# Four quarters at once and both column halves: re-tiling a delta-rule recurrence and a gated linear attention on TensorE

## The chip, the cores and the metric

The kernel runs on all 8 cores of one Trainium2 chip. Every core computes one block of 128 tokens of the output, from a copy of the sequence that ends with its block, so the cores do the same work and exchange nothing. The metric is the device time in microseconds of the slowest core. A core has TensorE (PE in the profile, its weight loads PEld), VectorE (DVE), ScalarE (ACT), GpSimd (POOL), and SyncE (SP), which here only issues DMAs.

## The reference, cut to what matters

The model has two layers. Layer 0 feeds two groups of heads, gated linear attention (GLA, 4 heads, keys of 64, values of 128) and RWKV-7 (8 heads of 64 by 64); layer 1 is sliding-window attention. The change touches the inner part of layer 0 only, in float32:

```python
def rwkv7_scan(r, decay, k, v, a_vec, b_vec):        # state S (v by k) per head
    def step(S, inp):
        sa = einsum('bhvk,bhk->bhv', S, a_t)
        S = S * w_t[..., None, :] + sa[..., None] * b_t[..., None, :] + v_t[..., None] * k_t[..., None, :]
        return S, einsum('bhvk,bhk->bhv', S, r_t)
def gla_chunked(q, k, v, g):                          # chunks of 64 tokens
    att = where(causal, einsum('bnihd,bnjhd->bnhij', q * exp(b - ref), k * exp(ref - b)), 0.0)
    o   = einsum('bnhij,bnjhv->bnihv', att, v) + einsum('bnihd,bnhdv->bnihv', q * exp(b), S_prev)
    S   = S * chunk_decay + k_decayed^T v
```

## The kernel before, in words

The 1024 tokens are 16 chunks of 64 (`C`). Only the last 256 tokens (4 chunks, `TAILS`) need outputs; the 12 chunks ahead of them only carry the state. Three functions come one after the other, each with a barrier at its end: `project0`, `invert_chunks` (line 850 on), `run_chunks` (line 1093 on), and after them `mix_and_out_project` and layer 1.

**Invert.** RWKV in chunk form needs, for every chunk and head, the inverse of a 64 by 64 triangular matrix. `invert_chunks` works two chunks at a time, 8 rounds for 16 chunks, an even chunk and an odd one (`STREAMS = 2`). Four pairs of heads lie on the partitions (`PAIRS`), one head in partitions 0 to 63, the other in 64 to 127, so a product of a pair is two 64x64 products on the diagonal quarters of the array (rows 0-63 with columns 0-63, rows 64-127 with columns 64-127). The stages of a round, each for both chunks, on TensorE in this order: `u0`, `a_prod` of the coming even chunk, `xt1`, `turn_a`, `u1`, `y`, `a_prod` of the coming odd chunk, `w`. `product` (line 893) issues them; `a_prod` and `y` have 128 moving columns, the others 64. `w` (line 932) alone uses all four quarters. Every float32 product shows as two MATMUL rows in the trace. ScalarE copies the results of `a_prod` (`keep_ab`), `xt1`, `turn_a` and `y` out of PSUM, VectorE does `keep_l` (of `a_prod`), `join` (of `u0` and `u1`), `set_x0` and the odd half of `w`'s result. `AB` and `L` have one buffer per stream.

**Run.** `run_chunks` walks over the 16 chunks in steps; every engine has its own ordered list of stages for a step (`stages(...)`), and semaphores tie the engines together. The recurrence of a step: `u(c)` on TensorE (8 products, weights `VS`, moving `WS`), `keep_u` on ScalarE, `state(c)` on TensorE (8 products of `KB` and `VU`), `state(c)` on VectorE (`VS` of the next chunk = decayed state + product), then `u(c+1)`. The 8 products contract over 128 partitions (values in the upper 64, state or U in the lower 64) and all write the lower 64 partitions:

```python
heads(BANK_U, low, lambda h: (WS[:, c, h, :], VS[c % 2][:, h]), "u_prod")
...
last = pe.matmul(PS[bank][rows, h * C:(h + 1) * C], *products(h), start=True, stop=True)
```

So only one column half of the array is in use. VectorE's `decay` scales the state with a copy of the decays (`GST`) that a DMA laid out beside it. GpSimd makes `KBG` (`decay_kb`, two instructions of 128x256), TensorE turns it (`turn_kb`), ScalarE copies it to `KB`. `keep_v` on ScalarE copies the values of the next chunk into `VS` and into `VU` (two instructions).

In the steps up to 5 TensorE also sums the GLA state tile by tile (`turn_gla_tile`, `sum_gla_pair`: products of 128 by 128 with 256 moving columns of which half is used); VectorE copies the turned tiles (`keep_gla_tile`), and TensorE waits for that before `sum_gla_first`, which in an even step stands ahead of `state`. Steps 6 to 9 do GLA for the 4 tail chunks: GpSimd writes K and Q of two heads into block-diagonal tiles (`stage_k`, `stage_q`), TensorE `attend_gla`, `turn_gla`, `products_gla` and `turn_gla_output`; `r_products` (steps 6, 8, 10, 11) prepare the RWKV outputs with a block-diagonal `RS`. On VectorE `norm_gla` stands ahead of `state` in a step, and `gate_gla` behind `decay`; `attend_gla` waits for the gate of two chunks before. From step 12 on TensorE multiplies the gated GLA outputs by the output weights (`project_gla`, 8 rows of 512 columns), and does `output`, which contracts over 128 partitions and alternates the column half from one product to the next.

Of the kernel before, what the change touches and what calls it, by code (L numbers as in the profile page):

```python
# [19 lines left out]
I32 = mybir.dt.int32  # L20
# [76 lines left out]
def trunk(nc, x, xres, w0t, wup, gkup, wout0, w1t, wv1, bv1, wout1, par, bout1, fnorm, ident_d, bdones_d,  # L97
          upward_d, scan_d, strict_d, own_d, joint_d, cos_d, sin_d, band_d, out):
    root = ExitStack()
    with root:  # L100
# [39 lines left out]
        with layer0:  # L140
# [33 lines left out]
            GST = sb("GST", [P, PAIRS, 2, NC], ctx=layer0)  # L174
            upward = sb("upward", [P, C], ctx=layer0)
            run_tables = [(GST[C:, :, h, :], G[h * C:(h + 1) * C]) for h in range(2)] + [(upward[:], upward_d)]
# [8 lines left out]
            with loop:  # L185
                run_chunks(nc, sb, sem, chain, loop, PS, A0, RT, BK, VT, QK, GV, G, GG, GST, WS, small, ident, upward, run_tables_in, SG,
                           MK[:], col("gla_norm"), WO0, ((WO0, wout0),), wo_in)
# [660 lines left out]
def invert_chunks(nc, sb, sem, ctx, PS, A0, BK, XB, WS, GK, GG, small, ident, strict, masks, joint_in, next_tables, next_tables_in):  # L848
# [18 lines left out]
    AB, X0, XT0, XT1, M0, M1 = (buf(n) for n in ("AB", "X0", "XT0", "XT1", "M0", "M1"))  # L867
    L, Y = ([sb(f"{n}I{u}", [P, PAIRS, 2, C], ctx=ctx) for u in both] for n in ("L", "Y"))
# [8 lines left out]
    def after(eng, name, n):  # L877

        if n > 0:
            eng.wait_ge(s[name], n)  # L880

# [4 lines left out]
    with nc.Block() as block:  # L886
# [6 lines left out]
        def _(pe):  # L893
# [6 lines left out]

            def a_prod(c):

                after(pe, "ab_kept", c - 1)
                after(pe, "l_kept", c - 1)
                product(BANK_A[c % 2], lambda q, rows: A0[rows, q, cols(c)], lambda q, rows: BK[rows, :, q, cols(c)], "a_prod", 2 * C)

            def u0(c):
# [3 lines left out]
                product(BANK_U[c % 2], lambda q, rows: AB[c % 2][rows, q], lambda q, rows: XT0[c % 2][rows, q], "u0_prod")  # L911
# [12 lines left out]
            def u1(c):  # L924
                after(pe, "xt1_kept", c + 1)
                product(BANK_U[c % 2], lambda q, rows: AB[c % 2][rows, q], lambda q, rows: XT1[c % 2][rows, q], "u1_prod")

            def y(c):
                after(pe, "l_kept", c + 1)
                after(pe, "at_kept", c + 1)  # L930
                product(BANK_Y[c % 2], lambda q, rows: XT1[c % 2][rows, q], lambda q, rows: L[c % 2][rows, q], "y_prod", 2 * C)

            def w(c):
# [4 lines left out]
                for q in range(PAIRS):  # L938
                    for i in range(2):
                        for h, rows in halves():  # L940
                            out_half = (h + i) % 2
                            dst = PS[BANK_W[h]][out_half * C:(out_half + 1) * C, (c % 2 * PAIRS + q) * C:(c % 2 * PAIRS + q + 1) * C]
                            last = pe.matmul(dst, Y[c % 2][rows, q, out_half], M1[c % 2][rows, q], start=True, stop=True)
                if c % 2:
                    last.then_inc(s["w_prod"], 1)

            for c in both:
                a_prod(c)
# [1239 lines left out]
```

## Time and profile before

| what | value |
|---|---|
| median of 3 runs | 553.16 us (552.24 to 554.4) |
| the profiled execution | 553.16 us, span 551.4 us on core 7 |
| spans of the 8 cores | 548.8 to 551.4 us, granted clock 0.985 to 0.992 |
| busy, share of the span | PE 92%, PEld 77%, DVE 63%, ACT 50%, POOL 19% |
| invert stage | 279.4 to 350.1 us |
| run stage | 350.1 to 442.3 us |

Busy time of an engine is the time in which at least one of its instructions is under way. Matmuls overlap in the pipeline, so the cadence of a group is read from the starts of consecutive groups, not from the duration of one.

### The profile page before, as it was taken

The numbers are of one execution on the slowest core, as the hardware profiler recorded it, in microseconds if no ns is written. First come the engines' busy times: TensorE is split into PE (matmuls) and PEld (weight loads), VectorE is DVE, ScalarE is ACT, GpSimd is POOL, SyncE is SP. The second block draws the span as 40 slices with busy tenths as digits, with TensorE's granted clock in tenths as the row PEclk, the third lists the DMA queues.
The fourth block names the chain that finished last, engine by engine and source line by source line (L and its number), as shares of the span: only waits on it lengthen the run. The fifth ranks groups of instructions, "written<-read, shape, count | busy, mean of one in ns | idle before, by whom it ended". The sixth has DMA issues, their size and how long they took to land. (4 is left out here: it accounts for less than half of the span.)

```text
span 551.4 us, 12490 instructions; the slowest of 8 cores (548.8 to 551.4 us)
## 1 busy us (share of the span) xinstructions
PE 508.6 (92%) x5216; PEld 425.4 (77%) x5216; DVE 349.1 (63%) x694; ACT 273.1 (50%) x505; POOL 103.9 (19%) x99
## 2 busy tenths in 40 slices
PE   0989987999999999999989999899999998999995
PEld 0889765778787788888879999788887653888883
DVE  1654738694966699999846675455664267484462
ACT  3856946677858253721154545557554241213332
POOL 1401000000003331431300000542412000633601
PEclk9999989899999999999999999999999999999998
DMA  7801121222113321221000000440000079477300
GB/s 217 303 4 51 31 73 38 77 77 60 56 41 81 108 78 38 77 77 49 1 6 5 5 4 5 154 156 1 1 1 2 1 209 324 120 217 259 131 1 38
DMA packets 11975, 43.84 MB, mean 80 GB/s; under 512 B 2480, under 2 KB 3600, under 8 KB 11408
## 3 DMA queue, kind: packets, MB, share of 16 engines
q1 hardware_dynamic: 11920, 43.05, 25.3%
q8 instruction: 41, 0.67, 0.5%
q14 instruction: 14, 0.11, 0.1%
HBM read 42.49 MB, written 0.52 MB: 78 GB/s over the span
## 5 line engine op out<-in xcount | busy, mean ns | idle before, releaser
L239 PE MATMUL ps<-HNH,WH 128*128 128x512 f32 (+2 forms) x208 | 69.8, 355 | 6.5 <-ACT VQ L565 6.5
L239 PE MATMUL ps<-HNL,WH 128*128 128x512 f32 (+2 forms) x208 | 68.5, 348 | 0.0
L230 PE MATMUL ps<-HNH,WH 128*128 128x512 f32 (+2 forms) x176 | 62.4, 355 | 0.0
L230 PE MATMUL ps<-HNH,WL 128*128 128x512 f32 (+2 forms) x176 | 61.2, 348 | 0.0
L230 PE MATMUL ps<-HNL,WH 128*128 128x512 f32 (+2 forms) x176 | 61.2, 348 | 0.0
L239 PEld LDWEIGHTS ps<-HNH,WH 128*128 128x128 f32 x208 | 40.8, 196 | 16.4 <-issue 10.9
L239 PEld LDWEIGHTS ps<-HNL,WH 128*128 128x128 f32 x208 | 40.9, 196 | 4.6
L242 PE MATMUL ps<-HNH,WL 128*128 128x512 f32 (+2 forms) x208 | 40.3, 336 | 0.0
L1482 ACT ACTIVATE VU<-ps 64x512 f32<-64x512 f32 x32 | 18.8, 586 | 39.7 <-PE ps L1239 39.7
L230 PEld LDWEIGHTS ps<-HNH,WH 128*128 128x128 f32 x176 | 33.8, 192 | 5.9 <-issue 2.0
L1186 POOL TENSOR_TENSOR KBG<-BK,G 128x256 f32<-128x256 f32 x30 | 18.4, 633 | 103.6 <-POOLq L886 82.7
L230 PEld LDWEIGHTS ps<-HNL,WH 128*128 128x128 f32 x176 | 33.7, 191 | 4.2
L230 PEld LDWEIGHTS ps<-HNH,WL 128*128 128x128 f32 x176 | 33.7, 192 | 3.9
L242 PEld LDWEIGHTS ps<-HNH,WL 128*128 128x128 f32 x208 | 32.9, 189 | 4.1
L1407 DVE TENSOR_TENSOR VS<-VQ,ps 64x512 f32<-64x512 f32 x15 | 10.4, 691 | 31.7 <-PE ps L1239 31.7
L366 POOL TENSOR_TENSOR WL<-WR,WH 128x1024 fp32r<-128x1024 f32 x8 | 20.4, 2546 | 45.0 <-PE ps L230 39.4
L563 ACT ACTIVATE RAW<-ps,par 128x512 f32<-128x512 f32 (+1 forms) x22 | 14.2, 647 | 25.3 <-PE ps L230 25.3
L384 PE MATMUL ps<-ident,BK 128*128 128x128 f32 x64 | 10.8, 317 | 16.6 <-DVE BK L671 16.2
L366 POOL TENSOR_TENSOR WL<-SG,WH 128x1024 fp32r<-128x1024 f32 x1 | 2.4, 2380 | 123.2 <-PE ps L230 123.2
L818 DVE TENSOR_TENSOR VQ<-VQ 128x480 f32<-128x480 f32 (+14 forms) x30 | 23.8, 794 | 1.0
L384 PEld LDWEIGHTS ps<-ident,BK 128*128 128x128 f32 x64 | 8.1, 159 | 18.6 <-issue 13.8
L1797 POOL CAST WO1H<-BK 128x1024 fp32r<-128x1024 f32 x8 | 8.5, 1063 | 72.5 <-POOLq L1565 54.4
(312 smaller groups left out, 1215.7 us busy)
## 6 DMA issues: line engine op xcount, KB each, us to landing
WR<-in_w0t SPq DMA_DIRECT2D x15, 512.0 KB, 3.8
GV<-in_w1t SPq DMA_DIRECT2D x10, 512.0 KB, 5.5
BK<-in_x SPq DMA_DIRECT2D x8, 512.0 KB, 13.2
A<-in_w0t SPq DMA_DIRECT2D x8, 512.0 KB, 3.8
WO<-in_wout SPq DMA_DIRECT2D x1, 4096.0 KB, 16.6
BK<-in_wout SPq DMA_DIRECT2D x1, 4096.0 KB, 23.3
W1B<-in_w1t SPq DMA_DIRECT2D x8, 512.0 KB, 5.8
RAW<-in_w0t SPq DMA_DIRECT2D x6, 512.0 KB, 3.8
```

Of the source, the lines that this page charges most:

```text
L230: last = pe.matmul(out, a, b, start=(k == 0 and i == 0), stop=(k == n - 1 and i == 2))
L239: pe.matmul(out, ah, b, start=(k == 0 and i == 0), stop=False)
L242: last = pe.matmul(out, lows(k)[0], highs(k)[1], start=False, stop=(k == n - 1))
L366: ins = pool.tensor_tensor(WL[:, n % 2], landing(n), WH[:, n % 3].bitcast(F), ALU.subtract)
L384: last = pe.transpose(PS[4 + g % 4][:, j * P:(j + 1) * P], XR[:, 2 * i + j, k * P:(k + 1) * P], ident[:])
L563: act.activation(RAW[:, n % 2, c0 + 1:c0 + 1 + width], bank[:, 0:width], ACT.Copy, scale=mu)
L818: link(dve.tensor_tensor(step[:, :, :, 0:r], step[:, :, :, 0:r], x[:, :, :, r:r + 1].to_broadcast([P, 2, NC, r]), ALU.mult))
L1186: ins = pool.tensor_tensor(KBG[d % 2][:, :, i, :], BK[:, i, :, cols(d)], G[:, :, d:d + 1].to_broadcast([P, PAIRS, C]), ALU.mult)
L1407: dve.tensor_tensor(VS[(c + 1) % 2][low], SD, by_head(BANK_S, low), ALU.add).then_inc(s["s_kept"], 1)
L1482: act.activation(dst, src, ACT.Copy).then_inc(s[done], 1)
L1797: pool.tensor_copy(high[:, k, :], raw[:, k, :]).then_inc(wo1_split, 1)
```

## The change

It does five things. (1) In the invert stage `a_prod` and `y` of the even and the odd chunk are issued together by `pair_product`: the even chunk on the diagonal quarters, the odd one on the antidiagonal quarters, so its result lands in the other partition half. The copies of the odd chunk (`keep_ab`, `keep_l`, `keep_y`) move it back, in two instructions of 64 partitions each in place of one. `AB` and `L` get four buffers, and the order of the stages changes: `u0` of the coming chunks and `join(coming, 0)` go to the end of a round, `keep_l` and `keep_ab` of the coming chunks ahead of `join(now, 1)` and `keep_y`. (2) In the run stage heads of even number write one column half and heads of odd number the other; so `keep_u`, `state`, `decay` become two instructions of 64x256 where one of 64x512 stood, `keep_v` stays at two instructions that each fill both tiles, `decay_kb` becomes four 64-partition instructions where two of 128 stood, and the `GST` copy and its two DMAs go. (3) `sum_gla_pair` becomes four products of 64 weight columns and 128 moving columns per tile, alternating the column half. (4) GLA of the tail works per head on diagonal quarters from `QK` itself, so the block-diagonal tiles and GpSimd's staging go; K is turned in `attend_gla`. (5) `r_products` has twice as many products of half the moving columns, and `stage_r` writes into `RF`, which replaces `RS` and `shift_r`.

```diff
+            def pair_product(banks, lhs, rhs, done, c, n):
+                for q in range(PAIRS):
+                    for u in both:
+                        for h, rows in halves():
+                            last = pe.matmul(PS[banks[u]][sides[(h + u) % 2], q * n:(q + 1) * n], lhs(c + u, q, rows), rhs(c + u, q, rows),
+                                             start=True, stop=True)
+                        if q == PAIRS - 1:
+                            last.then_inc(s[done], 1)
-                for stage, chunks in ((u0, now), (a_prod, coming[:1]), (xt1, now), (turn_a, now), (u1, now), (y, now),
-                                      (a_prod, coming[1:]), (w, now)):
+                for stage, chunks in ((xt1, now), (turn_a, now), (a_prod, coming[:1]), (u1, now), (y, now[:1]), (u0, coming), (w, now)):
...
 # VectorE's order in a round of the invert stage
-                for c in now:
-                    join(c, 0)
                 if r:
                     keep_w_odd(r - 1)
                 for c in coming:
                     set_x0(c)
+                for c in coming:
+                    keep_l(c)
                 for c in now:
                     join(c, 1)
                 for c in coming:
-                    keep_l(c)
+                    join(c, 0)
...
-                after(act, "u1_prod", c - 1)
+                after(act, "u1_prod", c - 3)
-                act.activation(AB[c % 2][:], a[:, :, 1], ACT.Copy).then_inc(s["ab_kept"], 1)
+                for dst, src in moved(c):
+                    ins = act.activation(AB[c % 4][dst], a[src, :, 1], ACT.Copy)
+                ins.then_inc(s["ab_kept"], 1)
...
 # run stage
-                for i in range(2):
-                    ins = pool.tensor_tensor(KBG[d % 2][:, :, i, :], BK[:, i, :, cols(d)],
-                                             G[:, :, d:d + 1].to_broadcast([P, PAIRS, C]), ALU.mult)
+                for e, rows in halves():
+                    for i in range(2):
+                        at_half = i if e else 1 - i
+                        ins = pool.tensor_tensor(KBG[d % 2][rows, :, at_half, :], BK[rows, i, :, cols(d)],
+                                                 G[rows, :, d:d + 1].to_broadcast([C, PAIRS, C]), ALU.mult)
...
-                    last = pe.matmul(PS[bank][rows, h * C:(h + 1) * C], *products(h), start=True, stop=True)
+                    last = pe.matmul(PS[bank][half_rows[h % 2], h // 2 * C:(h // 2 + 1) * C], *products(h), start=True, stop=True)
...
-                return pe.matmul(PS[BANK_GS[q]][:, 0:2 * P], KTOK[i % 2][:, q * P:(q + 1) * P],
-                                 VTOK[i % 2][:, 2 * q * P:2 * (q + 1) * P], start=(i == 0), stop=(i == TILES - 1))
+                for e, rows in halves():
+                    h = 2 * q + e
+                    last = pe.matmul(PS[BANK_GS[q]][rows, 0:P], KTOK[i % 2][:, h * C:(h + 1) * C],
+                                     VTOK[i % 2][:, h * P:(h + 1) * P], start=(i == 0), stop=(i == TILES - 1))
...
-                dve.tensor_tensor(SD, VS[c % 2][low], GST[low, ...], ALU.mult).then_inc(s["decayed"], 1)
+                for e, rows in halves():
+                    ins = dve.tensor_tensor(SD[rows], of_parity(VS[c % 2][rows], e), G[rows, :, c:c + 1].to_broadcast([C, PAIRS, C]), ALU.mult)
+                ins.then_inc(s["decayed"], 1)
...
-                dve.tensor_tensor(VS[(c + 1) % 2][low], SD, by_head(BANK_S, low), ALU.add).then_inc(s["s_kept"], 1)
+                for e, rows in halves():
+                    ins = dve.tensor_tensor(of_parity(VS[(c + 1) % 2][rows], e), SD[rows], by_pair(BANK_S, rows), ALU.add)
+                ins.then_inc(s["s_kept"], 1)
...
-                keep(VU[c % 2][low], by_head(BANK_U, low), "u_kept")
+                for e, rows in halves():
+                    ins = act.activation(of_parity(VU[c % 2][rows], e), by_pair(BANK_U, rows), ACT.Copy)
+                ins.then_inc(s["u_kept"], 1)
```

## Rows read from the trace of the kernel before

**Rows 1.** Windows: busy us (instructions) per engine, granted clock, DMA share.

```profile
279.40:350.10 70.70, 66.91 (x2048) 65.82 (x2048) 42.07 (x104) 35.27 (x80) 0.00 (x0) 1.00 0.02 5
```

**Rows 2.** Timeline of TensorE in the invert stage: start, us, engine, line.

```profile
285.07 1.13 PE L898 MATMUL ps<-M0I,X0I 64*64 64x64 f32 x32
...
290.42 1.20 PE L943 MATMUL ps<-M1I,YI 64*64 64x64 f32 x62
291.42 1.13 PE L898 MATMUL ps<-XT0I,ABI 64*64 64x64 f32 x32
292.35 1.07 PE L898 MATMUL ps<-BK,A 64*64 64x128 f32 x16
293.23 1.13 PE L898 MATMUL ps<-M0I,X0I 64*64 64x64 f32 x32
...
296.03 1.95 PE L898 MATMUL ps<-LI,XT1I 64*64 64x128 f32 x32
```

**Rows 3.** Timeline of ScalarE and VectorE in that stage, and VectorE's decay suffix by line.

```profile
290.34 0.76 ACT L1049 ACTIVATE ABI<-ps 128x256 f32<-128x256 f32 x2
290.85 0.81 DVE L977 TENSOR_TENSOR LI<-ps,MK 128x256 f32<-128x256 f32 x2 [2.31 <-ACT ABI L1049]
...
295.79 0.91 DVE L987 COPY_PREDICATED M1I<-MK,ps 128x256 f32<-128x256 int32 x2
...
L1002 DVE TENSOR_TENSOR small<-small,GG 128x2 f32<-128x2 f32 x11 | 1.8, 164 | 0.4
```

**Rows 4.** Timeline of TensorE in the last `output`, products of alternating column half.

```profile
440.67 0.32 PE L1265 MATMUL ps<-WS,VU 128*64 128x64 f32 x4
...
440.90 0.32 PE L1265 MATMUL ps<-WS,VU 128*64 128x64 f32 x4
```

**Rows 5.** Timeline of the run stage, steps 2 to 6.

```profile
362.08 1.15 PE L1239 MATMUL ps<-VS,WS 128*64 128x64 f32 x16
...
363.26 0.59 ACT L1482 ACTIVATE VU<-ps 64x512 f32<-64x512 f32 x1 [1.85 <-PE ps L1239]
...
364.17 1.15 PE L1239 MATMUL ps<-VU,KB 128*64 128x64 f32 x16
...
365.78 0.69 DVE L1407 TENSOR_TENSOR VS<-VQ,ps 64x512 f32<-64x512 f32 x1 [2.57 <-PE ps L1239]
...
369.87 1.13 PE L1302 MATMUL ps<-VTOK,KTOK 128*128 128x256 f32 x4
...
370.84 0.38 PE L1294 MATMUL ps<-ident,VQ 128*128 128x128 f32 x2
...
371.59 1.15 PE L1239 MATMUL ps<-VS,WS 128*64 128x64 f32 x16
...
380.34 1.12 PE L1239 MATMUL ps<-VS,WS 128*64 128x64 f32 x16
```

**Rows 6.** Three lines by source: durations ns min/median/max, first and last start.

```profile
L1399 DVE TENSOR_TENSOR VQ<-VS,GST x15: 687/689/975, 351.0 to 429.3; 64x512 f32<-64x512 f32 x15
L1444 DVE TENSOR_SCALAR KTOK<-KTOK,small x8: 273/390/1398, 394.9 to 418.4; 128x128 f32<-128x128 f32 x8
L1186 POOL TENSOR_TENSOR KBG<-BK,G x30: 612/620/954, 350.2 to 415.3; 128x256 f32<-128x256 f32 x30
```

**Rows 7.** Timeline of the run stage, tail steps: `r_products`, step 9, steps 11 and 12.

```profile
397.30 1.58 PE L1364 MATMUL ps<-RS,BK 128*64 128x128 f32 x16
398.81 0.66 PE L1318 MATMUL ps<-VQ,GKS 128*128 128x64 f32 x4
399.40 1.15 PE L1239 MATMUL ps<-VS,WS 128*64 128x64 f32 x16
...
406.02 0.63 PE L1318 MATMUL ps<-VQ,GKS 128*128 128x64 f32 x4 [0.67 <-DVE SG L1451]
...
416.77 1.12 PE L1239 MATMUL ps<-VS,WS 128*64 128x64 f32 x16
...
420.65 3.67 PE L1376 MATMUL ps<-WO,SG 128*128 128x512 f32 x8 [0.41 <-DVE SG L1451]
```

More of the change, by code:

```diff
@@ L942, in w @@
                             dst = PS[BANK_W[h]][out_half * C:(out_half + 1) * C, (c % 2 * PAIRS + q) * C:(c % 2 * PAIRS + q + 1) * C]
-                            last = pe.matmul(dst, Y[c % 2][rows, q, out_half], M1[c % 2][rows, q], start=True, stop=True)
+                            last = pe.matmul(dst, Y[c % 2][rows, q, 1 - i], M1[c % 2][rows, q], start=True, stop=True)
                 if c % 2:
                     last.then_inc(s["w_prod"], 1)
+            a_prod(0)
             for c in both:
-                a_prod(c)
+                u0(c)
             for r in range(ROUNDS):
@@ L1017, in _ @@
                 keep_l(c)
+            for c in both:
+                join(c, 0)
             for r in range(ROUNDS):
@@ L1085, in _, with run_chunks @@
                         stage(c)
+                for c in coming:
+                    keep_ab(c)
                 for c in now:
                     keep_y(c)
-                for c in coming:
-                    keep_ab(c)
             keep_w_even(ROUNDS - 1)
-def run_chunks(nc, sb, sem, chain, ctx, PS, A0, RT, BK, VT, QK, GV, G, GG, GST, WS, small, ident, upward, tables_in, SG, GS, gla_norm,
+def run_chunks(nc, sb, sem, chain, ctx, PS, A0, RT, BK, VT, QK, GV, G, GG, WS, small, ident, upward, tables_in, SG, GS, gla_norm,
                W, loads, loads_in):
@@ L1361, in r_products @@
                 after(pe, "ar_kept", j)
-                for i, rows in halves():
-                    for q in R4:
-                        last = pe.matmul(PS[BANK_R][rows, q * P:(q + 1) * P], BK[:, i, q, tail_cols(j)],
-                                         RS[j % 2][:, q].rearrange("p h t -> p (h t)"), start=True, stop=True)
+                for h in R8:
+                    for i in range(2):
+                        rows = half_rows[i if h % 2 else 1 - i]
+                        last = pe.matmul(PS[BANK_R][rows, h * C:(h + 1) * C], BK[:, i, h // 2, tail_cols(j)], RF[j][:, h],
+                                         start=True, stop=True)
                 last.then_inc(s["r_prod"], 1)
@@ L1416, in keep_gla_state @@
                 for q in R2:
-                    for h, rows in halves():
-                        ins = dve.tensor_copy(GS[rows, q], PS[BANK_GS[q]][rows, h * P:(h + 1) * P])
+                    ins = dve.tensor_copy(GS[:, q], PS[BANK_GS[q]][:, 0:P])
                 ins.then_inc(s["gs_set"], 1)
@@ L1485, in keep_u @@
                 after(act, "u_prod", c + 1)
-                keep(VU[c % 2][low], by_head(BANK_U, low), "u_kept")
+                for e, rows in halves():
+                    ins = act.activation(of_parity(VU[c % 2][rows], e), by_pair(BANK_U, rows), ACT.Copy)
+                ins.then_inc(s["u_kept"], 1)
             def keep_v(d):
```

185 lines of the change are left out of this document (86 added, 99 removed).

## The prediction

> **What bounds the kernel now.** I read the table of stages by windows first. In the invert stage TensorE is busy 66.9 of 70.7 us at full granted clock, VectorE 42.1 and ScalarE 35.3 [rows 1]. So TensorE sets its pace. The timeline says the same of a round: the starts of one product group follow the end of the last, and `xt1` of round 0 and of round 1 start 8.16 us apart [rows 2]. In the run stage a step from one `u` to the next took 4.57 us on average over steps 2 to 5 (362.08 to 380.34) [rows 5]. `state(c)` on VectorE had ended at 366.47 in a step whose successor began when the turning of the GLA tile was through; the same one step later: `u` at 371.59 follows the turn that began at 370.84 [rows 5]. TensorE again, though the chain of the recurrence is close behind: `u` 1.15, `keep_u` 0.59, `state` 1.15, VectorE 0.69, and four hand-overs of about 0.03, 3.7 us in all [rows 5]. That is the floor under the step if only other work is taken off.
>
> **Prices of packing.** The cadence is start to start over the number of rows. Same column half each time, 128 weight rows: `u` to its successor, 1.15 less the overlap of the last row, 16 rows, about 67 ns each [rows 5]. Alternating column halves, same shape: the two rows shown are 0.23 us apart and hold 4 records each, with one group of 4 of the sister product between, so 8 records in 0.23 us, 29 ns each [rows 4]. Two diagonal quarters: 32 records of 64 columns in 0.93 us, 29 ns; 32 of 128 columns in 1.74 us (`y`, 1.95 less the tail of 0.2), 54 ns. Four quarters: `w`, 62 records in 1.00 us, 16 ns [rows 2]. The chip thus does what the change wants of it, in shapes already in this kernel. Not shown: four quarters with 128 columns. Bounds 54 ns (no gain) and 27 ns (half); I take 27, as `w` stands to the two-quarter products.
>
> **Invert stage.** On TensorE `a_prod` and `y` go from 1.74 each to 0.87 per round: 8.16 becomes 6.4 to 6.5. But copies out of PSUM now stand in a loop. Time 0 is the start of `xt1(now)`. `xt1` and `turn_a` take 0.93 each, the `a_prod` pair 0.87, its result is there at 3.0. `keep_ab`: one copy of 0.38 for the even chunk, two for the odd one (rows show the time of an instruction to follow its columns, not its partitions: the 64x512 of L1482 takes 0.59 and so does the 128x512), so 4.1. `keep_l` of the odd chunk waits for that: two VectorE instructions at 0.42 and 0.34 behind each other, 4.9. Only then comes `join(now, 1)`, 0.91 for two [rows 3], first one done at 5.35. `u0(coming)` waits for it, while TensorE was through `u1` and `y` at 4.55: a stall of 0.8. Then 0.93 for `u0`, 1.06 for `w`, and the next `xt1` at 7.35. `keep_y` (y at 4.75, one copy 0.6 and two more) is done at 6.3, just in time for the odd chunk of `w`. So 7.35 for 8.16, seven periods: -5.7. VectorE is now in the loop, so its extras cost: the suffix chain, 1.8 busy and 0.4 of waits [rows 3], minus 0.7 of slack, delays `keep_w_odd` and `turn_a`, +1.5, and two GLA decays +0.5. The first round waits for a longer `keep_ab` and `keep_l`: +0.7. Sum of the stage **-3.0**. Bounds: -11.5 if the loop doesn't bind, 0 if every hand-over costs more.
>
> The Trainium skill, TensorEngine Tiling (Array Packing), section PSUM Bottleneck, warns of just this: tiling speeds TensorE up but not the evacuation of PSUM, which may become the bottleneck. The rule of halved column work alone would give -11.5 here, that page's warning the smaller figure; the rows favour the warning, as the copies of a 64-partition half cost as much as whole ones.
>
> **Run stage, the recurrence.** `u` and `state` issue in 0.47 instead of 1.07, results after 0.66 instead of 1.15. `keep_u` becomes two copies of 256 columns: 0.38 each, ends overlapping a little, 0.72 for 0.59. `state` on VectorE 0.75 for 0.69, `decay` 0.75 for 0.69. Chain: 0.66 + 0.72 + 0.66 + 0.75 + 0.12 = 2.9 us for 3.7. `sum_gla`: four rows of 256 columns took 0.97 (369.87 to 370.84); eight rows of 128 in alternating halves take 0.44 (bounds 0.44 and 0.9). TensorE in an odd step: 0.47 + two turnings 1.02 + 0.47 + 0.44 + tile turn 0.75 = 3.15; in an even one 2.7.
>
> Two things eat at it. First VectorE: `keep_gla_tile` (1.02) comes behind `state` and `decay`, and an even step has `sum_gla_first` ahead of `state`. Second GpSimd: `decay_kb` is four instructions of 0.62 where two stood, 2.5 us per step, and no step is as long as two of them any more. Where the two engines met before, `decay` went from 0.687 to 0.975, and the scaling in `norm_gla` from 0.27 to 1.4; GpSimd's own instruction from 0.61 to 0.95 [rows 6]. In the new order `decay` nearly always runs while GpSimd does. I add 0.25 to each of its two instructions, 0.5 in all (bounds 0 and 2 x 0.62). Then the tile is kept 2.0 us into an even step, `state` follows it, the step is 3.7 us; an odd one 3.4. Steps 1 to 5: 3.4, 3.7, 3.4, 3.7 and 2.9 (the last has no tile), 17.2 for 22.9. Step 0 gains nothing, since the first `decay_kb` takes 2.5 instead of 1.25 and TensorE waits for it, about balancing the shorter products (+0.1). **-5.7**.
>
> The Trainium skill, SBUF — State Buffer, section "SBUF: two separate sides", says more: the port pair that VectorE and GpSimd share is an exclusive lock held for the whole instruction, and a VectorE operation with two SBUF inputs contends with a GpSimd operation that reads SBUF. By it `decay` waits out a GpSimd instruction each time; that is a rival below.
>
> **Run stage, steps 6 to 11.** They took 36.4 us (380.34 to 416.77) [rows 5, 7]. TensorE loses 0.6 on each of 12 groups `u` and `state` (7.3), `r_products` goes from 1.5 (397.30 to 398.81) [rows 7] to 32 records at 29 ns, 0.93, four times (2.3), and the GLA products about 0.8 per chunk (an estimate from the two-quarter cadences) 3.2: 12.8 us less. Not all of it arrives. In step 9 `attend_gla` waited for the gate, 6.62 us after `u` [rows 7]. That chain is `u`, `keep_u`, the root and norm of GLA, `state`, `decay`, the gate. Now: `u` -0.5, `keep_u` +0.13, a wait of `state` for its product -0.5, `state` and `decay` +0.1 and +0.5, K turned later and `stage_r` ahead of `keep_u` +0.2: 6.5, and `attend` with the turning of K 0.5. Step 9 stays at 7.1 of 7.2, step 8 comes to about the same 7.0 (its TensorE content was 7.55), and steps 10 and 11 inherit `keep_gla` late, 8.4 together for 10.2. Steps 6 and 7 have no norm: 3.35 and 4.5 for 11.5. Sum 30.4: **-6.0**. GpSimd's `stage_k` and `stage_q` were hidden before, so their going brings nothing by itself.
>
> **Steps 12 to the end.** `project_gla` came 3.88 us behind `u` of step 12 (416.77 to 420.65) [rows 7] and hangs on the last norm and gate: -0.3. Steps 13 and 14 are all TensorE: two groups at -0.6 each, -2.4. The last `u` and its keep: -0.45. `output` alternated already. **-3.1**. The layers behind start later or earlier with the stage and are not touched.
>
> **Sum.** -3.0 - 5.6 - 6.0 - 3.1 = -17.7. The profiled execution is 553.16, its span 551.4, and the median of the runs is 553.16 as well: 553.2 - 17.7 = 535.5, rounded to **535.5 us**.
>
> **The rivals.**
> - *TensorE sets the pace everywhere.* Then 11.5 in the invert stage, and in the run stage 31 groups at 0.6, 6 x 0.55, and 5.5 of GLA and r: 27; in all 38, 514.5 us. For it: 92% busy. Against: the chain of 2.9 us in a step, the row with a wait for the gate. 4%.
> - *The chains are shorter than I make them* (pairs of copies overlap, `decay` doesn't meet GpSimd): half-way, about 526 us. 17%.
> - *GpSimd holds VectorE fully.* Each half of `decay` waits out 0.62, 2.0 us for a decay; even and odd tile steps come to 4.1, steps 8 and 9 get longer than before by 0.5, and GpSimd's four instructions plus waits (3.3 us and the clearing of `RF`) near the step: the run stage gains 8 instead of 15: 543 us. For it the 0.975 and 1.4 in rows 6. 22%.
> - *The halves don't overlap* in the new mixtures (other end of the bounds). Then all copies are paid and nothing is got: a round 8.4 with +2 for the decays, +3.7; `r_products` 32 records at 67 ns, 2.1 for 1.5, +2.4; GLA +1 per chunk, 4; keeps +0.2 in the few steps bound by the chain: slower, 562 us. It decides from a cadence of about 55 ns in `u`. Against it the 29 ns of rows 4. 5%.
> - A case of no measurable change: the gains in the run stage, and a loss of the same size in the invert stage: 3%.
>
> **How the numbers follow.** My forecast has 49%. The range from 526 to 546 holds it, the shorter chains and the GpSimd case, and leaves out the ends. Apart by more than 0.5% (2.8 us, about what a measurement of this kernel can tell from no change): faster 0.91, within 0.03, slower 0.06.
>
> **What would show it.** Right: `u` and `state` at about 0.66 per group of 16; `a_prod` and `y` at about 27 ns a record; an invert stage 3 us shorter, with TensorE waiting for `join` (L987 or its successor) ahead of `u0`, near 0.8 us a round; tile steps of 3.4 to 3.7; step 9 as long as before; `decay` above 0.41 on average per instruction while GpSimd is at work. Wrong: no wait of TensorE in the invert stage, steps at 2.9 or below, or records of `u` still 67 ns apart.

## The result and the profile after

Eight timed runs of the changed kernel gave 556.17 us (555.27 to 559.02), eight of the kernel before beside them 553.38 us (552.24 to 554.6): ratio 1.0053, 95% interval 1.0032 to 1.0074. The change made the kernel slower by 2.8 us; 535.5 was forecast, with a range up to 546. The profiled execution took 556.63 us, its slowest core 4. All stages below are core 4's, unless a range over the eight cores is given; before, its invert stage was 70.7 us, as on core 7 [rows 1], and its run stage 92.3. Over the eight cores the invert stage took 76.9 to 78.5 us for 70.7 to 70.9, the run stage 85.3 to 89.9 for 92.2 to 92.3, and what lies behind them 106.9 to 108.5 for 108.5 to 109.3. The chip has a second, slower state that hits some executions of any kernel; medians and ratios here leave them out.

The page after, part 1 and two groups of part 5:

```profile
PE 487.3 (88%) x5392; PEld 400.2 (72%) x5392; DVE 359.8 (65%) x727; ACT 281.9 (51%) x529; POOL 116.2 (21%) x107
...
L1216 POOL TENSOR_TENSOR KBG<-BK,G 64x256 f32<-64x256 f32 x60 | 37.2, 640 | 109.3 <-POOLq L892 89.5
...
L1503 ACT ACTIVATE VSU<-ps 64x256 f32<-64x256 f32 x32 | 12.1, 379 | 27.7 <-PE ps L1248 27.4
```

Windows of the kernel after, in the order of [rows 1]: the invert stage, the run stage, the first `xt1`, and a stretch of step 12. The number behind the engines is the granted clock; 0.50 is 1.2 GHz.

```profile
280.66:358.26 77.60, 58.48 (x2048) 54.57 (x2049) 45.90 (x112) 43.03 (x97) 0.01 (x1) 0.98 0.02 4
358.26:447.50 89.24, 77.11 (x1153) 59.00 (x1153) 53.89 (x117) 49.09 (x114) 41.93 (x66) 0.90 0.14 49
287.00:290.00 3.00, 2.88 (x54) 2.88 (x56) 2.04 (x6) 0.77 (x3) 0.00 (x0) 0.50 0.00 0
426.00:430.00 4.00, 4.00 (x6) 1.53 (x5) 1.00 (x3) 0.00 (x0) 0.00 (x0) 0.50 0.00 0
```

TensorE's busy time in the invert stage fell from 66.9 us [rows 1] to 58.5, so the packing did its work, and the stage grew by 6.9 us all the same: 19 us of it are idle on TensorE for 3.8 before. The waits of TensorE in that stage say where:

```profile
PE ps L904 <- DVE M1I L1005: 6.5, 7, 1.0
PE ps L904 <- issue: 4.1, 6, 0.9
PE ps L904 <- DVE M0I L1005: 2.8, 1, 2.8
PE ps L904 <- DVE WS L1012: 2.0, 3, 1.6
PE ps L904 <- ACT ABI L1070: 1.1, 1, 1.1
```

(Sum, times, longest, us.) The first line is `u0` behind `join(now, 1)`, 1.0 a round, which the prediction named. The second is none of its terms: gaps in the middle of a product group, with no semaphore waited for. The timeline after, first the loop of a round, then such a gap, then the start of the run stage, one tile step, and step 12:

```profile
291.52 1.18 ACT L1070 ACTIVATE ABI<-ps 128x256 f32<-128x256 f32 x3 [0.49 <-PE ps L912]
292.80 0.86 DVE L994 TENSOR_TENSOR LI<-ps,MK 64x256 f32<-64x256 f32 x2 [0.37 <-ACT ABI L1070]
293.69 0.77 DVE L1005 COPY_PREDICATED M1I<-MK,ps 128x256 f32<-128x256 int32 x2
294.27 1.09 PE L904 MATMUL ps<-XT0I,ABI 64*64 64x64 f32 x30 [1.00 <-DVE M1I L1005]
...
297.27 0.82 PE L904 MATMUL ps<-ident,A 64*64 64x64 f32 x21
298.78 0.50 PE L904 MATMUL ps<-ident,A 64*64 64x64 f32 x10 [0.69 <-issue]
299.18 1.03 PE L912 MATMUL ps<-BK,A 64*64 64x128 f32 x29
299.99 0.22 PE L904 MATMUL ps<-XT1I,ABI 64*64 64x64 f32 x1
...
358.25 7.79 POOL L1216 TENSOR_TENSOR KBG<-BK,G 64x256 f32<-64x256 f32 x12 [89.55 <-POOLq L892]
361.03 1.12 PE L1287 MATMUL ps<-ident,KBG 128*128 128x128 f32 x4 [1.86 <-POOL KBG L1216]
...
375.91 0.69 PE L1248 MATMUL ps<-VSU,WS 128*64 128x64 f32 x16 [0.20 <-DVE VSU L1422]
377.55 0.69 PE L1248 MATMUL ps<-VSU,KB 128*64 128x64 f32 x16
378.06 0.61 PE L1311 MATMUL ps<-VTOK,KTOK 128*64 128x128 f32 x8
379.46 0.69 PE L1248 MATMUL ps<-VSU,WS 128*64 128x64 f32 x16
...
420.82 2.58 DVE L1458 TENSOR_SCALAR KTOK<-KTOK,small 128x128 f32<-128x128 f32 x2
420.91 2.41 POOL L1240 TENSOR_TENSOR RT<-RT,BK 128x1024 f32<-128x1024 f32 x1
423.45 0.69 PE L1367 MATMUL ps<-ident,KTOK 128*128 128x128 f32 x2 [1.95 <-ACT KB L1498]
425.43 6.02 PE L1390 MATMUL ps<-WO,SG 128*128 128x512 f32 x8 [0.23 <-DVE SG L1465]
```

Against [rows 5], `state` and its successor now stand 0.51 us apart, where the prediction had 0.47 for 1.07, and this odd step takes 3.55 us. Against [rows 7], `project_gla` begins 5.2 us behind `u` of its step (420.23) and not 3.9, and its eight rows take 6.02 us for 3.67, at half clock. Ahead of it the norm's scaling of two tiles took 2.58 us, all the time in which GpSimd made its product for `RT`.

### The profile page after: what moved, and what is told of

The parts are those of the page before. It is cut to its first block and busy times, and to the rows that moved or that the text cites. A ratio compares the mean times of both kernels' runs of the same rounds, so it can differ in the third digit from the quotient of the medians.

```text
span 554.8 us, 12877 instructions; the slowest of 8 cores (548.9 to 554.8 us)
## 1 busy us (share of the span) xinstructions
PE 487.3 (88%) x5392; PEld 400.2 (72%) x5392; DVE 359.8 (65%) x727; ACT 281.9 (51%) x529; POOL 116.2 (21%) x107
## 5 line engine op out<-in xcount | busy, mean ns | idle before, releaser
L1216 POOL TENSOR_TENSOR KBG<-BK,G 64x256 f32<-64x256 f32 x60 | 37.2, 640 | 109.3 <-POOLq L892 89.5
L1503 ACT ACTIVATE VSU<-ps 64x256 f32<-64x256 f32 x32 | 12.1, 379 | 27.7 <-PE ps L1248 27.4
L1422 DVE TENSOR_TENSOR VSU<-VQ,ps 64x256 f32<-64x256 f32 x30 | 12.5, 418 | 19.8 <-PE ps L1248 19.4
```

What stands on the lines that cost most here:

```text
L1216: ins = pool.tensor_tensor(KBG[d % 2][rows, :, at_half, :], BK[rows, i, :, cols(d)], G[rows, :, d:d + 1].to_broadcast([C, PAIRS, C]), ALU. ...
L1422: ins = dve.tensor_tensor(of_parity(VS[(c + 1) % 2][rows], e), SD[rows], by_pair(BANK_S, rows), ALU.add)
L1503: ins = act.activation(of_parity(VU[c % 2][rows], e), by_pair(BANK_U, rows), ACT.Copy)
```

## The experiments

Eighteen kernels besides. Several keep one stage of the kernel before and take the other from the change; in those with just one stage changed, except where said, the two halves of `W` for even heads stand exchanged between the stages, which alters numbers and no instruction. "Stage" is core 4's.

**One stage alone.** `e1_inv_only` takes `invert_chunks` of the change, `e2_run_only` takes `run_chunks`:

```diff
-invert_chunks(before) + run_chunks(before)
+invert_chunks(after)  + run_chunks(before)     # e1
+invert_chunks(before) + run_chunks(after)      # e2
```

> Only the invert stage of the change, the run stage as before. If the invert stage of the change is slower by itself (theory: VectorE's keep_l stands in the loop ahead of join and u0, and TensorE's waits open gaps in its instruction supply), this is 5 to 7 us slower than before: 559. Rival: the invert stage is as fast as predicted (3 us gained) and its longer stretch in the changed kernel comes from the other part: 550.

Measured: ratio 1.0147 (1.0125 to 1.0169), stage 77.0 us for 70.7. That is 8 us, of which the stage holds 6.3. Most of the rest lies in the run stage, whose code is that of before: 93.0 to 94.8 us over the eight cores for 92.2, with its first 10 us granted 0.66 to 0.83 of the clock for 1.00.

> Only the run stage of the change, the invert stage as before. Theory: it gains about 4 us, 549 to 550, since in the trace after it took 88.3 us for 92.2; TensorE's clock falls at its start and at its end. Rival: the fall of the clock in the run stage comes from the thinner invert stage ahead of it; then the start of the run stage keeps its full clock here and the gain is 6 us or more, 547.

Measured: 549.06 us, ratio 0.9941 (0.992 to 0.9962), run stage 89.0 for 92.3. Both stages miss, the invert stage even in its sign.

**Invert: `keep_l` out of the loop.** `e3_inv_keepl_last` is e1 with `keep_l(coming)` behind both joins on VectorE.

```diff
-for c in coming: keep_l(c)
 for c in now: join(c, 1)
 for c in coming: join(c, 0)
+for c in coming: keep_l(c)
```

> The invert stage of the change (run stage as before) with VectorE's keep_l of the coming chunks put behind both joins, so that join(now, 1) no longer waits for keep_ab. If that wait is the loop, the stall of TensorE ahead of u0 (1.0 us a round in the trace after) goes, and with it the gaps marked issue (4.3 us in the stage): rounds of 6.9 to 7.2 us for 8.7, 10 us faster than the invert part alone and about 5 us faster than before, 548. Rival, the gaps come from the instruction rate of the packed products: the stall goes, the gaps stay, only 6 us faster than the invert part alone.

Measured: ratio 1.0105 (1.0087 to 1.0123), stage 74.0 for 77.0. The wait ahead of `u0` went, but the round of the decay suffix grew from 9.45 to 11.2 us, and the odd chunk's `w` waited 0.5 a round for `keep_y`: `keep_l` had only been put in another's way. Of the 3.0 us won against e1, 2.5 are gaps without a wait (3.6 in e1, 1.1 here).

**Invert: which part costs what.** `e8_inv_whole_copies` is e1 with every copy out of PSUM whole and unmoved (the odd chunks' numbers are wrong by it). `e11_inv_y_only` is the kernel before with `y` alone in pairs on four quarters. `e12_inv_order_only` has the order and buffers of the change, but `a_prod` and `y` one chunk after the other on the diagonal, and whole copies.

```diff
-return ((sides[0], sides[1]), (sides[1], sides[0])) if c % 2 else ((slice(0, P), slice(0, P)),)
+return ((slice(0, P), slice(0, P)),)                      # e8, e12
-... (u1, now), (y, now), ...
+... (u1, now), (y_pair, now[:1]), ...                      # e11
```

> The invert stage of the change alone, with the odd chunk's keep_ab, keep_l and keep_y as one instruction of 128 partitions each; they don't move the halves back, so the odd chunks' numbers are wrong and the packing on TensorE is the same. This takes 0.4 + 0.44 us out of the loop of copies and 0.6 out of keep_y. If the moved copies are the cause of the lost gain, rounds fall by 0.8 us and the stage by 6 us against e1_inv_only: to the time of before. Rival: order and gaps in the instruction supply are the cause; then 2 us or less.

> The kernel before, with only y of both chunks of the pair on four quarters (the odd chunk's on the antidiagonal, its keep_y in two moved copies); a_prod, keep_ab and keep_l stay whole and in their places. Theory (the loss of the stage lies in the loop through keep_ab and the two keep_l instructions, which this leaves alone): 0.87 us less TensorE a round, of which keep_y's longer way takes up to 0.4: period 7.3 to 7.8, stage 65 to 68 us for 70.7, ratio 0.990 to 0.995. Rival (any less densely filled TensorE loses the gain to a lower granted clock and to gaps without a wait in the groups): stage 70 to 73 us, ratio 0.999 to 1.004.

> The kernel before with the order of products and the doubled buffers of the changed invert stage, but A B^T and y of both chunks on the diagonal quarters one chunk after the other, and all copies whole. Theory (order costs nothing; the packed products gain 1.7 us a round and the moved copies lose more): TensorE full, period 8.2 to 8.4, stage 70.5 to 72.5, ratio 0.999 to 1.003. Rival (the new order itself puts join and u0 behind each other on the path, whatever the copies): period 8.9 and above, stage 76 or more, ratio 1.009 or more.

Measured: e8 ratio 0.9982 (0.9964 to 0.9999), stage 69.3 us; e11 ratio 1.0049 (1.0023 to 1.0075), stage 71.6; e12 ratio 1.0192 (1.001 to 1.0375; one of its three executions took 567.25 us, the others 559.1), stage 75.1. So on a stage of 70.7 us: the new order +4.4 (about 1.4 of it, an estimate, is a granted clock of 0.84 for 1.00 over the first 9 us), the packed products on top of it -5.8 (75.1 to 69.3, with 3.8 of gaps without a wait in e8 and none in e12), the moved copies +7.7 (to 77.0 in e1). My theory for e11 fell, and the rival's time came, half by its own reason: there is no gap without a wait, and in the stage it is `keep_y` that holds TensorE, but behind the stage the clock fell. The run stage, unchanged, took 92.2 to 94.6 us over the eight cores; on seven its first 10 us were granted 0.68 to 0.84 and on the eighth, the one with 92.2, 1.00. In e8 and e12, with whole copies, all cores kept 1.00 and 92.2 to 92.3 us there. So of e11's 2.7 us the stage holds 0.9. The timeline of e11:

```profile
305.29 1.07 PE L898 MATMUL ps<-BK,A 64*64 64x128 f32 x16
306.17 0.69 PE L956 MATMUL ps<-M1I,YI 64*64 64x64 f32 x32
307.39 0.69 PE L956 MATMUL ps<-M1I,YI 64*64 64x64 f32 x32 [0.53 <-ACT YI L1080]
307.90 1.10 PE L898 MATMUL ps<-XT0I,ABI 64*64 64x64 f32 x32
```

`w` of both chunks takes 1.73 us (306.17 to 307.90) for 1.00 [rows 2]: the odd half waits for the third copy of `keep_y`. The 0.8 won in `y` is gone.

**Invert: the gaps.** `e15_inv_filler` is e1 with 40 small products (64x64, one quarter, results overwritten) ahead of the first `xt1`, where TensorE waits 2.8 us; `e17_inv_filler_half` has 20; `e16_change_filler` is the whole change with the 40.

```diff
 def xt1(c):
+    if c == 0:
+        for n in range(40):                                # e17: 20
+            rows = sides[n % 2]
+            pe.matmul(PS[BANK_Y[0]][rows, 0:C], ident[rows, rows], ident[rows, rows], ...)
     after(pe, "m0_kept", c + 1)
```

> Invert stage of the change, run stage of before, with 40 extra small products on TensorE, one quarter each, in its 2.8 us wait for the first join (their results are overwritten). Theory A (the gaps marked issue sit where the instruction stream has a boundary and TensorE has run ahead of its supply): the same records as before with 40 more ahead, so each gap moves 40 products (about 1.2 us) earlier, out of turn_a into xt1 or w, and stays 0.2 to 0.9 us, 3 to 5 us in sum. Theory B (they come from what the neighbours do at that point of a round, for instance a shared port): they stay in turn_a at the same place and size. For the clock: full from the first xt1, its 32 records at 1.13 instead of 1.97, stage 75.3 to 76 us for 77.0, ratio 1.010 to 1.013; rival: the half clock stays, 77.0 to 77.5.

> As the hybrid with the change's invert stage alone and 40 small products, but with 20. Theory (the gaps hang on where the boundaries of the instruction stream fall in a round, not on the clock): the shift of 20 products is too small or falls elsewhere, gaps without a wait come back in some rounds, 1 to 4 us in all, stage 73 to 76 us, ratio 1.003 to 1.010. Rival (the clock or the busy start cured them): as with 40, no gap, stage 71.7 to 72.3, ratio 0.999 to 1.003.

> The whole change, with nothing added but the 40 small products in the first wait of the invert stage. Theory (the gaps without a wait and the half clock at the start are what the invert stage lost beyond the moved copies; both go as in the hybrid): invert stage 71.7 to 72.5 for 77.6 us, run stage 88 to 89.2, 549.5 to 551.5 us, ratio 0.993 to 0.998. Rival (it was a peculiarity of the hybrid's instruction stream): stage 75 or more, ratio 1.001 or more.

Measured: e15 ratio 1.0012 (0.9995 to 1.0028), stage 71.7; e17 1.013 (1.0084 to 1.0175), stage 77.3; e16 550.96 us, 0.9966 (0.9947 to 0.9986), stage 71.0 for the change's 77.6. Forty products that compute nothing turn the change from slower into faster. On e15 neither theory came true: the gaps neither moved nor stayed, they went. TensorE's waits in the stage, e16:

```profile
PE ps L904 <- DVE M1I L1009: 7.1, 7, 1.0
PE ps L904 <- DVE WS L1016: 2.0, 3, 1.6
```

and e17:

```profile
PE ps L905 <- issue: 4.8, 5, 1.7
PE ps L905 <- DVE M1I L1010: 4.3, 7, 1.0
...
PE ps L964 <- issue: 2.6, 2, 1.5
...
PE ps L913 <- issue: 0.4, 1, 0.4
```

On core 4 the gaps sum to 4.3 us with no extra product, to 7.8 with 20 and to nothing with 40, while the granted clock behind the first round is 1.00 in all three. The other cores warn against reading a rule out of that. All eight run the same stream, and with 20 products they lose from 0.0 us (core 1, stage 71.2) to 10.1 (core 0, stage 79.2). In the change they lose 3.4 to 5.1, with 40 products 0.0 to 0.3 (e15 and e16).

What is fixed is their place. Count TensorE's product rows from the first of the stage. In the change every gap of every core has exactly 373, 875, 1126, 1377, 1629, 1755 or 1880 rows ahead of it, and in e17 374, 500, 625, 751, 876, 1128, 1253, 1379, 1504, 1630 or 2006, its 40 added rows (20 products) counted. That is one grid, 125.5 rows wide, and the added products move what stands on it, as theory A of e15 had it. The DMA queue that the profile calls "instruction" (q8) brings a packet of 16 KB for each step of the grid. For the changed kernel, core 4, here are its packets in slices of 1 us from 318 (16 is one packet), and the gaps of that stretch:

```profile
GB/s 16 0 0 0 0 16 0 0 16 0 0 0 0 16 0 0 0 16 0 0 0 0 16 0 0 0 16 0 0 0 0 16 0 0 16 0 0 0 0 0
325.35 0.91 PE L904 MATMUL ps<-ident,A 64*64 64x64 f32 x25 [0.27 <-issue]
334.20 1.09 PE L904 MATMUL ps<-ident,A 64*64 64x64 f32 x30 [0.89 <-issue]
342.73 0.33 PE L904 MATMUL ps<-M0I,X0I 64*64 64x64 f32 x3 [0.76 <-issue]
351.39 0.45 PE L904 MATMUL ps<-M0I,X0I 64*64 64x64 f32 x8 [0.90 <-issue]
```

Over the eight cores of the ten kernels that have such gaps in this stage there are 286 of them, and each ends 1.2 to 1.7 us behind the landing of one of these packets (median 1.4). So the gaps are TensorE waiting for its own next block of instructions. What stays open is why the packets come late on seven cores of e17 and in time on core 1, and with it why 40 products ahead cure the gaps.

The start at full clock gives the rest: `xt1` of the first round, 32 records, took 1.15 us in e16 and 1.97 in the change.

**Run: the product for `RT`.** `e4_run_rt_late` is e2 with GpSimd's product behind the last norm, `e5_run_rt_gated` behind the last gate, `e9_before_rt_gated` the same wait in the kernel before.

```diff
 pool.wait_ge(s["staged_r"], TAILS)
+pool.wait_ge(s["g_norm"], TAILS)                           # e4
+pool.wait_ge(s["g_gated"], TAILS)                          # e5, e9
 pool.tensor_tensor(RT[:], RT[:], BK[:, 0, :, T0:T], ALU.mult)
```

> The run stage of the change alone, with GpSimd's product over RT held back until the last norm of GLA is done. In the trace after the scaling in norm took 2.58 us beside it. If the two lock each other out, it falls to about 0.6 and step 12 starts its project_gla 2 us earlier, with the clock not falling there (6.02 us for the 8 rows of 512 goes back to 3.7): 4 us faster than the run part alone. Rival, no lock: no change.

> The run stage of the change alone, GpSimd's product over RT now held back until the last gate of GLA is done, behind the VectorE instructions of step 12. Holding it only to the last norm gained nothing: the product then stood beside decay and the gate, and project_gla still waited 2.9 us. If it is the product's lock on VectorE, wherever it falls, project_gla of step 12 now starts 2 us sooner and, with less idle time ahead of it, at the full clock (3.7 us instead of 6.6): 4 to 5 us under the run part alone, 545. Rival: the wait of step 12 is the chain of root, norm and gate by itself; then under 1 us.

> The kernel before, with one wait added: GpSimd's product for RT starts only after the last gate. Theory (the lock between GpSimd's product and the norm's scaling is new in the change, because its steps 11 and 12 are shorter and the two fell beside each other there): nothing to win here, step 12 stays at 7.5 us, ratio 0.998 to 1.002. Rival (the product always costs, and the change only inherited it): step 12 near 6.7 us and project_gla early, -1 to -5 us, ratio 0.991 to 0.998.

Measured: e4 548.45 us, ratio 0.9934 (0.9918 to 0.9949), run stage 89.1; e5 543.69 us, 0.9822 (0.9799 to 0.9844), 84.1; e9 551.43 us, 0.9984 (0.9969 to 1.0), 91.2. Behind the norm the product met `decay` (2.90 us for a pair) and the gate instead, and `project_gla` came 2.9 us late. That happened on every core, but on cores 0, 2 and 4 its eight rows then took 6.4 us, at half clock, and on the other five 3.67, with a run stage of 86.2 us for 89.0 to 89.1; the slowest core sets the kernel's time, and it didn't fall. So about 2.8 of the 5 us below are the clock's, the rest the wait. Behind the gate, step 12 falls from 11.5 to 6.7 us: 5 us for one wait. In the kernel before the same wait is worth 1 us (step 12 from 7.48 to 6.56), so most of this cost is new. The product stood beside the last norm before the change too, whose pair of scalings took 1.59 us there (0.48 in e9), 2.58 in the change, but `project_gla` kept its full clock, 3.67 us for 6.02.

**Run: GpSimd's four instructions.** `e6_run_kb_two` is e5 with two instructions of 128x256 (keys of even heads land in the wrong half); `e10_run_kb_turned_apart` is e6 with that put right on TensorE; `e13_mended_run_stage` is e10 with the halves of `W` in their places, a whole version with the invert stage of before. `e14_change_mended_run` has the invert stage of the change instead.

```diff
-for e, rows in halves():
-    for i in range(2):
-        pool.tensor_tensor(KBG[d % 2][rows, :, i if e else 1 - i, :], BK[rows, i, :, cols(d)], ...)
+for i in range(2):
+    pool.tensor_tensor(KBG[d % 2][:, :, i, :], BK[:, i, :, cols(d)], ...)
-pe.transpose(PS[BANK_KB][:, q * P:(q + 1) * P], KBG[d % 2][:, q], ident[:])       # stays in e6
+for e in range(2):
+    for i in range(2):
+        pe.matmul(PS[BANK_KB][half_rows[i if e else 1 - i], q * P + e * C:q * P + (e + 1) * C],
+                  KBG[d % 2][:, q, i, :], ident[:, cols(e)], ...)
```

> As e5_run_rt_gated, and decay_kb as two instructions of 128 partitions, as before the change; the keys of even heads then lie in the wrong half, which changes numbers and not work. If GpSimd's four instructions (2.5 us a step) are what holds VectorE's decay (0.54 us on average for 0.41) and the first turn_kb, the stage starts about 1.2 us sooner and each of 12 steps loses 0.2 to 0.3: 4 us under e5. Rival, the chain of products and copies sets the steps: only the start, 1 us.

> Invert stage of before; run stage of the change with two decay_kb instructions on 128 partitions instead of four on 64, the halves of even heads exchanged by TensorE in the turning (16 records of 64 rows in alternating column halves for 4), and RT held until the last gate. Theory (GpSimd's four instructions cost decay, the norms and the start 6 us, and 16 alternating records take 0.46 us, as four did 0.5): run stage 77.6 to 79 us for 84.1 without it and 92.3 before, 538 to 540 us, ratio 0.970 to 0.974. Rival (the narrow records cost 67 ns each): 1.07 a turning, +0.5 us in each tile step and the late ones, run stage 84, ratio 0.982.

> Invert stage of before (its w alone writes even heads as the changed run stage reads them; same instructions), run stage of the change with two decay_kb instructions, keys turned apart in alternating column halves, RT held until the last gate. Theory (the loss of the whole change is the invert stage's, and in the run stage the four decay_kb instructions and the late product): stages 70.7 and 81.5 us, 541 to 543 us, ratio 0.977 to 0.982, as without the exchange in w. Rival (the exchange or the data change something that the hybrid hid): stage sum above 155 us, ratio over 0.985.

> The change as it is in its invert stage, with the mended run stage (two decay_kb instructions, keys turned apart, RT held until the last gate). Theory (the two stages add): 77.6 and 81.5 to 82.5 us, 548 to 550 us, ratio 0.990 to 0.995, 6.5 to 8 us above the kernel with the invert stage of before. Rival (the thinner invert stage lowers the clock of the run stage's start for good): run stage 84 or more, ratio 0.997 or above.

Measured: e6 537.51 us, ratio 0.9705 (0.9677 to 0.9733), run stage 77.6; e10 0.9782 (0.9717 to 0.9846), 81.4; e13 540.76 us, 0.9766 (0.9743 to 0.979), 80.9; e14 549.05 us, 0.9905 (0.9873 to 0.9938), stages 77.8 and 83.8. The two halves of GpSimd's work cost 6.5 us (84.1 to 77.6). Turning the keys apart gives 3.3 to 3.8 of it back: a turning takes about 0.97 us where I had said 0.46. The price of a row was right, 30 ns; the number wasn't, as 16 products are 32 rows, and I had counted 16. e14 stands 8.3 us above e13: over the eight cores its invert stage takes 76.8 to 77.8 us for 70.7 to 70.9, and its run stage 81.2 to 83.8 for 80.8 to 81.5, with the first 10 us granted 0.66 to 0.83 on seven cores and 1.00 on core 5, as in e13. So the stages don't quite add; on that point the rival of e14 had something.

The lock between the engines is seen in the timeline of e6, where the late product now meets `decay`:

```profile
404.17 0.85 DVE L1389 TENSOR_TENSOR VQ<-VSU,G 64x256 f32<-64x256 f32 x2
...
406.31 2.35 POOL L1215 TENSOR_TENSOR RT<-RT,BK 128x1024 f32<-128x1024 f32 x1 [3.77 <-DVE SG L1440]
406.93 2.45 DVE L1389 TENSOR_TENSOR VQ<-VSU,G 64x256 f32<-64x256 f32 x2
```

The pair that takes 0.85 us took 2.45. And the lines of the two instructions by source (min/median/max), after:

```profile
L1414 DVE TENSOR_TENSOR VQ<-VSU,G x30: 408/423/866, 359.0 to 436.1; 64x256 f32<-64x256 f32 x30
L1458 DVE TENSOR_SCALAR KTOK<-KTOK,small x8: 274/486/2377, 398.9 to 421.0; 128x128 f32<-128x128 f32 x8
```

and the norm's scaling in e6:

```profile
L1433 DVE TENSOR_SCALAR KTOK<-KTOK,small x8: 279/282/288, 384.5 to 404.0; 128x128 f32<-128x128 f32 x8
```

**Run: the clock.** `e7_run_filler` is e5 with 8 products of 128x128 ahead of the first turning and 8 ahead of `project_gla`.

```diff
+fill(BANK_R, 8)     # before the first turn_kb
+fill(BANK_G, 8)     # before project_gla
```

> As e5_run_rt_gated, with 8 products of the identity ahead of the first turn_kb and 8 ahead of the first project_gla, whose results nobody reads: TensorE is busy where it waited. If the granted clock falls because TensorE idles there (0.91 in the 20 us around the start of the stage in the run part alone, project_gla 6.59 us for 3.7), it stays at 1.0 and the two stretches cost 2 + 3 us less: 3 to 5 us under e5 or equal to it if e5 has already cured the second place (then 2). Rival: the clock falls for another reason; then this costs what the products take, up to 3 us.

Measured: 543.94 us, ratio 0.982 (0.9797 to 0.9844), run stage 83.0 for 84.1. The tile steps and step 10 win about 2.5 us, steps 11 and 12 give 1.5 back to the products themselves; by the time it is a draw.

**All mended.** `e18_all_mended` is the whole change with the run stage of e13, the 40 products, and on VectorE `join(now, 1)`, `keep_l(coming)`, `join(coming, 0)`.

```diff
-for c in coming: keep_l(c)
 for c in now: join(c, 1)
+for c in coming: keep_l(c)
 for c in coming: join(c, 0)
```

> The whole change with the mended run stage, the 40 small products, and the order on VectorE in the invert stage join(now, 1), keep_l(coming), join(coming, 0), so that keep_l stands in VectorE's wait for u0 and out of the loop to it. Theory (the 1.0 us ahead of u0 in each round is keep_l's pair of 0.86): period near 7.1 where the odd chunk's keep_y (0.5 a round) is the next to bind, invert stage 67 to 69.5, run stage 81 to 82.5, 538 to 541 us, ratio 0.971 to 0.977. Rival (keep_y and the way over XT0 bind at once): stage 71 to 73, ratio 0.978 to 0.982, no better than with the invert stage of before.

Measured: ratio 0.9784 (0.9734 to 0.9833), invert stage 67.3 us, run stage 84.0 (81.8 on core 0). `keep_l` now lies in the time in which VectorE waits for `u0`; what binds is the `keep_y` that e11 had shown. TensorE's waits in the invert stage of e18:

```profile
PE ps L963 <- ACT YI L1092: 3.7, 8, 0.7
PE ps L904 <- ACT ABI L1074: 1.1, 1, 1.1
```

As a whole kernel it is as fast as e13, within the intervals: both beat the kernel before by 2.2 to 2.3%, e13 on four executions, e18 on two and with an interval from 1.7 to 2.7%. In both the numbers are right.

## Why the prediction was wrong

Point by point, in us on core 4:

| step of the prediction | predicted | change | with the cause removed |
|---|---|---|---|
| invert stage | -3.0 | +6.9 | +0.3 (e16), -3.4 (e18) |
| start of run stage and tile steps | -5.6 | -1.0 | -5.6 (e6) |
| steps 6 to 11 | -6.0 | -3.7 | -6.3 (e6) |
| steps 12 to the end | -3.1 | +1.7 | -2.8 (e6) |

- *Prices of packing: right.* `u` and `state` 0.69 for 16 rows with 0.51 to 0.62 to their successor (0.47 taken), and the pairs of 128 columns at 28 ns a record (29 in 0.81 us, 299.18 to 299.99; 27 taken).
- *Invert stage, the loop: right in kind, short in size.* The stall ahead of `u0` was 1.0 for 0.8 and the undisturbed round 7.84 us (e16) for 7.35: seven rounds of 0.5 are the 3.3 by which e16 misses the -3.0. The two `keep_l` took 0.86 together for 0.76. The three copies of `keep_y` were "just in time" in the sum; e11 shows them late by 0.5, and e18 that they bind when the loop is relieved. The warning of the Trainium skill, TensorEngine Tiling (Array Packing), section PSUM Bottleneck, that the evacuation may become the bottleneck, agrees with e8 against e1: the moved copies cost 7.7 us, more than the 5.8 that packing brings net of its gaps.
- *Invert stage, the failed step:* "Sum of the stage -3.0. Bounds: -11.5 if the loop doesn't bind, 0 if every hand-over costs more." The upper bound assumed that TensorE without a wait runs at the cadence of the rows. It doesn't: 4.3 us of waits for its own instructions and a start at half clock, 6.6 us together by e16, lay outside it. Neither the supply of instructions nor the granted clock had a term in any part of the sum.
- *Run stage, the recurrence, the mis-sized term:* "I add 0.25 to each of its two instructions", and "the first `decay_kb` takes 2.5 instead of 1.25 ... about balancing the shorter products (+0.1)". The start was +2.5 (`u` of step 0 at 5.10 for 2.57 us): TensorE waited 1.86 for GpSimd, then ran at a granted clock of 0.50. With the invert stage of before (e2) it was at 4.10, so 1.0 of it came with the changed invert stage. The four instructions of 0.62 were sized right, and `decay` was priced too high, not too low: 0.54 on average for 0.42, so 0.12 for each and not 0.25. What the sum had too small is the wait of TensorE at the start (+0.1 for 1.8 in e5 and 2.5 in the change), and what it had at nothing is the norm's scaling in steps 8 to 10, 1.14, 0.99 and 0.57 for a pair that takes 0.48 in e6 (before: 1.08, 0.74, 0.48). All of it together is the 6.5 us between e5 and e6: 3.9 in the start and the tile steps, 2.6 in steps 6 to 11.
- *Luck in the run stage.* The -5.6 of e6 is not made as forecast: its step 0 gained 1.0 us where I had nothing, and its steps 1 to 5 gained 4.9 for 5.7, the last of them, without a tile, taking 3.55 for the 2.9 forecast. And e6's keys lie in the wrong half; with that put right (e13) the run stage gains 11.4 us, not 14.7.
- *Steps 12 to the end, the missing step:* GpSimd's product for `RT` had no term. I asked what GpSimd's removed work would bring (rightly, nothing) but not where its last instruction would land. It cost 5 us, through the norm, an idle TensorE, and `project_gla` at 1.2 GHz.
- *The rivals.* "GpSimd holds VectorE fully" had the mechanism and a fifth of the chance, with 543 us; it lacked the product for `RT`. By the Trainium skill, SBUF — State Buffer, section "SBUF: two separate sides", the shared pair is locked for the whole instruction; the rows agree, 2.45 us for a pair of `decay` beside 2.35 of the product, 2.58 for a scaling beside 2.41. The slower rival put its loss on halves that don't overlap, which was false: the sign came from other causes than the one I had given it.

Added up: 9.9 us of miss in the invert stage (6.6 gaps and clock, 3.3 the loop), 11.7 in the run stage (5.0 `RT`, 6.5 the four instructions, 0.2 between e2 and the change). With those of the run stage removed it gains 14.7 us (e6), the sum that was predicted, by the luck told above.

## What to carry to other kernels

When packing shortens the work of one engine, list the last and the longest instruction of every other engine and ask what it will now stand beside, also those that the change doesn't touch: a single wait was worth 5 us here. Before four-quarter products replace two-quarter ones, price the copies that bring moved halves back, whole loop by whole loop, and look for a way to exchange halves where an engine already passes. And before a stage of many small products is judged, try it with a few dozen idle ones ahead of it, and look at every core: its time can hang on when its instructions arrive, and the same stream cost one core nothing and another 10 us. A change in one stage can also cost clock in the next, so time both.

## What the runs showed of the hardware

- An instruction on 64 partitions takes as long as one on 128: the two moved halves of `LI` 0.86 us, the two whole ones 0.81 [rows 3]; 64x256 took 379 ns on ScalarE and 0.64 us on GpSimd, against 0.38 [rows 3] and 0.61 [rows 6] for 128x256. That was counted; the sum over a stage was not expected.
- TensorE can wait for its own instructions. Gaps of 0.2 to 1.8 us inside groups of quarter-size products stand only at steps of 125.5 product rows and end 1.2 to 1.7 us behind the landing of a 16 KB packet of the queue "instruction". They sum to 3.4 to 5.1 us over the eight cores of the change, 0.0 to 10.1 with 20 products ahead, 0.0 to 0.3 with 40.
- TensorE, idle for 2.8 us at the start of the invert stage and for much of 420 to 425 us, was then granted 0.50 for the first `xt1` and `turn_a` and for eight rows of 512 columns, which took 6.02 us for 3.67. In e4 the same wait of 2.9 us ahead of these rows left them at full clock on five cores and at half clock on three.
